# Other orders for the 48 matmuls of an output tile, chosen per stage

### What is the reference?

```python
proj = x @ w_in                                  # 8192 columns, split over the branches and their gates
a_out = (cb * short_conv(cc * ch)) @ w_conv_out  # gated short convolution
b_out = (silu(rg) * groupnorm(retention(q, k, v))) @ w_ret_out
m_out = mem_attention(mq, mk, mv) @ w_mem_out    # mk, mv = mem @ w_mem_kv for the prompt
merged = sum(sigmoid(gate_b + b_gate) * out_b)   # over the three branches
x = layer_norm(ALPHA * x + merged @ w_out)
x = layer_norm(ALPHA * x + square(relu(x @ w_up)) @ w_down)   # 4096 hidden columns
```

### What was edited?

`product` gets an argument `order`, and the helper `steps_of` writes the 48 (k, term, half) steps of a tile in one of six orders: `term` is the order of before (k, term, half innermost); `half` does all 24 steps of half 0 and then all of half 1; `row` does for each k three terms of half 0, then three of half 1; `swap` is `row` with the terms in the order 0, 2, 1; `block` (the last return) takes two k at a time, six steps of half 0 and then six of half 1; `snake` is `term` with the order of the two halves turned round from term to term, so that neighbours of different terms share their half. Each call site names an order per layer. `start` and `stop` are set on the first and the last step of each half. Helpers other than `product` are not touched.

```diff
@@ -520,20 +520,36 @@
         mm = nc.tensor.matmul
         pe.sem_inc(tile_done, RING)
 
-        def product(l, t, half_t, i, hi, lo, nk=KT, wait_k=None, within=None):
+        def steps_of(order, nk):
+
+            terms = range(3)
+            if order == "term":
+                return [(k, n, half) for k in range(nk) for n in terms for half in range(2)]
+            if order == "half":
+                return [(k, n, half) for half in range(2) for k in range(nk) for n in terms]
+            if order == "row":
+                return [(k, n, half) for k in range(nk) for half in range(2) for n in terms]
+            if order == "snake":
+                return [(k, n, (3 * k + n + half) % 2) for k in range(nk) for n in terms for half in range(2)]
+            if order == "swap":
+                return [(k, n, half) for k in range(nk) for half in range(2) for n in (0, 2, 1)]
+            return [(k + j, n, half) for k in range(0, nk, 2) for half in range(2) for j in range(2) for n in terms]
+
+        def product(l, t, half_t, i, hi, lo, nk=KT, wait_k=None, within=None, order="term"):
 
             pe.wait_ge(split_done, l * TILES + t + 1 + RING)
             pe.wait_ge(pair_free[i % 2], l * (TILES // 2) + half_t + 1)
-            n, last = 0, None
-            for k in range(nk):
-                if wait_k is not None:
+            steps, last = steps_of(order, nk), None
+            begun, seen = [False, False], set()
+            for at, (k, n, half) in enumerate(steps):
+                if wait_k is not None and k not in seen:
                     wait_k(k)
-                for w, x in ((w_hi, hi), (w_hi, lo), (w_lo, hi)):
-                    for half in range(2):
-                        last = mm(gp[:, 2 * (i % 2) + half, 0:HALF], w[:, i % 4, k * P:(k + 1) * P],
-                                  x(k, half), start=(n == 0), stop=(n == 3 * nk - 1))
-                    n += 1
-                if within is not None and k == nk // 2 - 1:
+                seen.add(k)
+                w, x = ((w_hi, hi), (w_hi, lo), (w_lo, hi))[n]
+                last = mm(gp[:, 2 * (i % 2) + half, 0:HALF], w[:, i % 4, k * P:(k + 1) * P], x(k, half),
+                          start=not begun[half], stop=all(half != later for _, _, later in steps[at + 1:]))
+                begun[half] = True
+                if within is not None and at == len(steps) // 2 - 1:
                     within()
             last.then_inc(tile_done, 1)
 
@@ -686,7 +702,7 @@
             four_a(l, T_RQK, ks_between=lambda: norm_stats(l - 1, 1, 1) if l else None)
             four_b(l, T_RQK, rot_a)
             for i in range(4, 8):
-                product(l, T_RQK + i, (T_RQK + i) // 2, i, *X)
+                product(l, T_RQK + i, (T_RQK + i) // 2, i, *X, order=("half", "row")[l])
 
             pe.wait_ge(short_in, l + 1)
             with pe.Fori(0, 2) as j:
@@ -867,11 +883,11 @@
 
             pe.wait_ge(b_ready, l * 9 + 9)
             for i in range(4):
-                product(l, T_RO + 4 + i, (T_RO + 4 + i) // 2, i, *B)
+                product(l, T_RO + 4 + i, (T_RO + 4 + i) // 2, i, *B, order=("half", "block")[l])
             for i in range(4):
-                product(l, T_RO + 8 + i, (T_RO + 8 + i) // 2, i, *X)
+                product(l, T_RO + 8 + i, (T_RO + 8 + i) // 2, i, *X, order=("row", "term")[l])
             for i in range(4):
-                product(l, T_RO + 12 + i, (T_RO + 12 + i) // 2, i, *B)
+                product(l, T_RO + 12 + i, (T_RO + 12 + i) // 2, i, *B, order=("snake", "swap")[l])
 
 
             pe.wait_ge(mem_split, l + 1)
@@ -902,7 +918,7 @@
 
             with pe.Fori(0, 4) as j:
                 for i in range(4):
-                    product(l, j * 4 + T_MQ + i, j * 2 + (T_MQ + i) // 2, i, *X)
+                    product(l, j * 4 + T_MQ + i, j * 2 + (T_MQ + i) // 2, i, *X, order=("swap", "half")[l])
 
 
             Z = (tiles_of(b_hi, 0), tiles_of(b_lo, 0))
@@ -910,11 +926,11 @@
 
             def gate_of(n, within=None):
                 t = T_AM + 4 * (n // 2) + n % 2
-                product(l, t, t // 2, n % 2, *X, within=within)
+                product(l, t, t // 2, n % 2, *X, within=within, order=("term", "row")[l])
 
             def out_of(n):
                 t = T_AM + 4 * (n // 2) + 2 + n % 2
-                product(l, t, t // 2, 2 + n % 2, *(Y if n >= KT else Z), nk=4)
+                product(l, t, t // 2, 2 + n % 2, *(Y if n >= KT else Z), nk=4, order=("term", "row")[l])
 
             pe.wait_ge(mq_ready, l * 4 + 4)
             pe.wait_ge(km_ready, l * 8 + 8)
@@ -1034,7 +1050,7 @@
 
 
             for i in range(4):
-                product(l, T_WO + i, (T_WO + i) // 2, i, *M,
+                product(l, T_WO + i, (T_WO + i) // 2, i, *M, order=("term", "half")[l] if i else "term",
                         wait_k=(lambda k: pe.wait_ge(m_ready, l * 8 + k + 1)) if i == 0 else None,
                         within=(lambda: norm_shift(l, 0)) if i == SHIFT_TILES else None)
             closing_four(l, T_WO + 4, 0, *M)
@@ -1086,12 +1102,13 @@
                     four_a(l, T_FF, ks_between=lambda: norm_stats(l, 0, 1))
                     four_b(l, T_FF, relu_a)
                     for i in range(4, 8):
-                        product(l, T_FF + i, (T_FF + i) // 2, i, *X)
+                        product(l, T_FF + i, (T_FF + i) // 2, i, *X, order=("row", "half")[l])
                 else:
                     for p in range(4):
                         seven_products(g, p)
                 for i in range(4 if last else 8):
                     product(l, g * 16 + T_FF + 8 + i, g * 8 + (T_FF + 8 + i) // 2, i, *B,
+                            order=(("row", "half", "row", "snake"), ("block", "swap", "half", "row"))[l][g] if i else "row",
                             wait_k=(lambda k: pe.wait_ge(hid_ready, l * 32 + g * 8 + (k + 1 if first else k // 2 * 2 + 2)
                                                          + 2)) if i == 0 else None,
                             within=(lambda: norm_shift(l, 1)) if last and i == SHIFT_TILES else None)
```

### What did one profiled run look like?

One profiled execution on the slowest core, in us unless ns is written; L12 is line 12 of the kernel. 1 busy time (PEld: TensorE's weight loads), 2 busy tenths in 40 slices (PEclk: granted clock), 3 DMA queues, 4 the chain that ended last, 5 costly groups with the idle time before them and its releaser, 6 DMA issues.

```text
span 2152.7 us, 39042 instructions
## 1 busy us (share of the span) xinstructions
PE 2129.5 (99%) x16164; PEld 2084.6 (97%) x16164; DVE 1060.6 (49%) x1689; ACT 519.5 (24%) x921; POOL 1311.8 (61%) x1533
## 2 busy tenths in 40 slices
PE   8999999999999999999999999999999999999997
PEld 8998999999999999999999989999999999999997
DVE  7156300533368873526791572006423787726257
ACT  3121011032014241414241210200410141514133
POOL 6644557645683948375765446576457748475574
PEclk9999999999999999999999999999999999999999
DMA  5314324234332323222323243342352213222331
GB/s 182 117 59 157 119 97 137 68 109 142 114 99 60 98 80 98 79 79 79 98 73 115 60 159 115 110 125 69 109 177 79 94 54 104 84 79 79 98 97 46
DMA packets 199930, 215.25 MB, mean 100 GB/s; under 512 B 5216, under 2 KB 192608, under 8 KB 199776
## 3 DMA queue, kind: packets, MB, share of 16 engines
q1 hardware_dynamic: 170304, 172.84, 25.6%
q10 hardware_dynamic: 29472, 40.20, 5.5%
HBM read 199.06 MB, written 13.97 MB: 99 GB/s over the span
## 4 chain that ended last, share of the span: by engine, by line
PE 96%; DVE 3%; ACT 0%; DMA 0%; issue 0%; ACTq 0%; DVEq 0%
PE gp L533 53%; PE gp L1056 12%; PE gp L559 8%; PE gp L549 7%; PE qb L639 7%; PE gp L711 4%; PE gp L885 1%; PE gp L897 1%; PE qb L679 1%; PE gp L706 1%; DVE r L2075 1%; DVE x_lo L1586 0%; DVE x_lo L1981 0%; DVE r L1975 0%; DVE r L1972 0%; DVE m_lo L1586 0%
## 5 line engine op out<-in xcount | busy, mean ns | idle before, releaser
L445 POOL TENSOR_TENSOR w_lo<-stage,w_hi 128x256 fp32r<-128x256 f32 x1072 | 870.3, 843 | 93.4 <-ACT w_hi L1140 71.9
L442 POOL TENSOR_SCALAR w_hi<-stage 128x1024 fp32r<-128x1024 f32 (+1 forms) x256 | 271.8, 1062 | 529.6 <-PE gp L533 257.1
L533 PE MATMUL gp<-b_hi,w_hi 128*128 128x288 f32 x1408 | 303.6, 297 | 0.0
L533 PE MATMUL gp<-x_hi,w_hi 128*128 128x288 f32 x1408 | 303.5, 297 | 0.0
L533 PE MATMUL gp<-x_hi,w_lo 128*128 128x288 f32 x1408 | 300.8, 295 | 0.0
L533 PE MATMUL gp<-x_lo,w_hi 128*128 128x288 f32 x1408 | 300.6, 295 | 0.0
L533 PE MATMUL gp<-b_hi,w_lo 128*128 128x288 f32 x1408 | 300.5, 295 | 0.0
L533 PE MATMUL gp<-b_lo,w_hi 128*128 128x288 f32 x1408 | 300.3, 295 | 0.0
L533 PEld LDWEIGHTS gp<-b_hi,w_hi 128*128 128x128 f32 x1408 | 226.4, 188 | 3.5 <-issue 3.1
L533 PEld LDWEIGHTS gp<-x_hi,w_hi 128*128 128x128 f32 x1408 | 226.6, 188 | 2.9 <-issue 2.6
L533 PEld LDWEIGHTS gp<-x_lo,w_hi 128*128 128x128 f32 x1408 | 226.4, 188 | 0.0
(11 more groups left out here) (281 smaller groups left out, 4369.2 us busy)
## 6 DMA issues: line engine op xcount, KB each, us to landing
stage<-in_w_in SPq DMA_DIRECT2D x62, 1024.0 KB, 5.7
stage<-in_w_up SPq DMA_DIRECT2D x32, 1024.0 KB, 5.4
stage<-in_w_down SPq DMA_DIRECT2D x32, 1024.0 KB, 5.2
stage<-in_w_ret_out SPq DMA_DIRECT2D x8, 1024.0 KB, 5.2
stage<-in_w_mem_kv SPq DMA_DIRECT2D x8, 1024.0 KB, 5.2
stage<-in_w_out SPq DMA_DIRECT2D x8, 1024.0 KB, 5.2
s_in_c<-in_ret_state ACTq DMA_DIRECT2D x8, 512.0 KB, 4.5
out_ret_sample<-s_in_c ACTq DMA_DIRECT2D x8, 512.0 KB, 3.6
```

The lines of the kernel that those rows point to most:

```text
L442: nc.gpsimd.tensor_scalar(hi, raw, 1.0, 1.0, ALU.mult, ALU.mult).then_inc(hi_done, 1)
L445: ins = nc.gpsimd.tensor_tensor(lo[:, k:k + 2, :], raw[:, k:k + 2, :], hi[:, k:k + 2, :].bitcast(F32), ALU.subtract)
L533: last = mm(gp[:, 2 * (i % 2) + half, 0:HALF], w[:, i % 4, k * P:(k + 1) * P], x(k, half), start=(n == 0), stop=(n == 3 * nk - 1))
```

### How long did it take before?

| what | value |
|---|---|
| time, median of 3 runs | 2154.86 us (2154.34 to 2154.99) |
| the profiled execution: span from first to last instruction | 2152.7 us |
| the profiled execution's own device time | not listed apart from the span; the median of the runs is 2.2 us above it |
| matmuls, and weight loads | 16164 each |
| of these `product` (L533) | 8832 matmuls |
| mean granted TensorE clock | 0.998 |

### What was expected?

The prediction took TensorE, busy 2129.5 of 2152.7 us, as the bound. Its terms -1.48 + 0.96 + 2.08 + 1.12 = +2.68 us on 2154.86 gave 2157.5 us (+0.12%), range 2155.2 to 2159.5.

### Faster or slower?

Change in run time: +0.12%.

| | median | span of the profiled execution |
|---|---|---|
| before | 2154.98 us (2153.98 to 2155.71, 20 runs) | 2152.7 us |
| after | 2157.77 us (2156.20 to 2158.29, 20 runs) | 2155.5 us |
| ratio | 1.0012, 95% interval 1.0006 to 1.0017 | |

A forecast was written before the change was run, and what follows sets the result against it.

The forecast's parts named there:

- The bound: Whole kernel: TensorE's matmul cost on L533 enters the time one for one; waits cost 0.
- Fast tiles lost: Tiles at 130.0 ns slow down: 8 in half +0.96 us, 13 in row +2.08, 7 in block +1.12.
- `block`: w_down of group 0, layer 1, and 4 slow tiles: 6.40 us a tile, so +1.12 us and 0.
- Saving of half: 37 slow tiles given order half take 6.36 instead of 6.40 us each: -1.48 us.
- row and swap on slow tiles: 75 slow tiles stay at 6.40 us, read from the row sums of L1056: 0.
- The tiles that keep `term`: Four layer 1 tiles behind block tiles keep their pace: 0, down to -0.64 us.
- snake: 7 slow tiles stay at 6.40 us: 0, down to -1.12; sign: layer 0's four tiles take 25.6 or 25.0 us.
- Slow pace only: Rival: new orders on L533 run only at 133.3 ns, half saves nothing: +4.5 us, 2159.3 us; chance 0.17.
- The order means nothing: Rival: on L533 pace depends on how a stage is entered, so fast tiles stay fast: 2154.9 us; chance 0.13.
- A fast pace for alternating orders: Rival: row and swap enter 130.0 ns where term missed it, 75 tiles gain 0.16 us: 2141 us; chance 0.22.

The follow-up runs named there:

- e1: Changed kernel with order term given back to the 28 tiles that ran at 130.0 ns before; 2154.30 us, ratio to before 0.9995.
- e3: Kernel before with a gap of 128 bytes ahead of x_hi, moving all activation buffers behind it; 2159.32 us (one run).
- e10: Kernel before with a gap of 64 bytes ahead of x_hi, orders of before; 2145.31 us (one run).
- e11: Kernel before with a gap of 32 bytes ahead of x_hi; 2161.04 us (one run).
- e8: Changed kernel with snake in all 156 tiles that ran at 133.3 ns before, term in the other 28; 2160.63 us (one run).
- e2: Changed kernel with half in every product but the 28 tiles at 130.0 ns and eight first tiles that wait row by row (term); 2150.53 us, ratio 0.9976.
- e4: Changed kernel with term everywhere but one half tile at the head of each long stage and loop round; 2141.91 us (one run).
- e5: As e4, but loop written out with only its first tile in half, and layer 1's first-stage half tile second; 2140.39 us, ratio 0.9930.
- e6: As e4, but two half tiles in a row at each head; 2153.31 us (one run).
- e7: As e4, but the head tiles do half 1 first and half 0 second; 2153.79 us (one run).
- e12: Orders of e5 (first stage of layer 1 all in term) plus a gap of 64 bytes ahead of x_hi; 2145.60 us, ratio 0.9955.
- e9: Orders of e7 plus a gap of 128 bytes ahead of x_hi; 2157.38 us (one run).

### Why was the prediction right?

*The bound.* That no other engine would pay for or be paid by TensorE's stream held. Waits are the same within 0.4 us, and the differences of the pieces on L549 sum to +2.9 us, where the span grew by 2.8.

*Fast tiles lost.* Forecast 13 x 0.16 + 7 x 0.16 + 8 x 0.12 = +4.16 us, measured +3.97. `row` is exact: group 0 of layer 0 took 76.80, 12 tiles at 6.40. `half` is exact in the first stage: +0.48. That this stage counts as a loss is in part luck, though. It is measured against the 24.96 us of the one trace of before, and `term` took 25.59 or 25.60 there in six of seven later traces (e1); against these `half` would have saved 0.15. `block` was priced too high. In layer 1, 76.45 less four half and one row tile leaves (76.45 - 25.44 - 6.40) / 7 = 6.373 us, where the forecast took 6.40 out of 6.36 to 6.40. e1 shows that group 0, 3.5 us of this term, is the cause of the loss.

*Saving of half.* Forecast -1.48 for 37 slow tiles. The loop of 16 gave -0.62 (forecast -0.64), the two groups of w_down -0.54 (forecast -0.56). e3 shows that the reason given, the place of the moving operand, is right for a shift of 128 bytes; the paces after shifts of 64 and 32 bytes (e10, e11) fit no rule tried here.

*row and swap on slow tiles.* Forecast 0, measured 0.01 us a piece (102.39 for the loop in `swap`). The row sums were the right rows to read. The tiles that keep `term` behind `block` stayed slow, as forecast: 76.68 us for the piece is 4 x 6.373 + 8 x 6.40 within 0.01.

*snake.* Forecast 0, with a lower end only. The prediction's sign for it was 25.6 or 25.0 us for four tiles; 76.82 less four half and four row tiles leaves 25.78. It costs 0.046 us a tile (e8), +0.3 us for seven. The step took `term` as the nearest row and left no room above it. That error and the one in `block` (4 slow tiles at -0.03 as well: 76.68 for 76.80) nearly cancel. So the mechanism held, and that the total came out to 0.1 us is luck. The prediction's own range, 2155.2 to 2159.5, is also slightly wider than its terms give: 2154.86 + 0.5 and + 4.5 are 2155.4 and 2159.4.

*The rivals.* Slow pace only: refuted by the 101.76 of the loop and by e2. The order means nothing: refuted by the same and by e1. The Trainium skill, "TensorE: Matmul & The Clock Gate", section "Back-to-back issue gap", which the prediction put beside this rival, calls its columns / 2.4 + 2.5 ns the gap of an isolated matmul. For a stream of weight loads and matmuls, which this kernel is, it gives measured spacings of about 81 ns at 128 and 131 ns at 512 columns. Both go by the columns alone, and the traces here do not: 288 columns took 132.5 (e2) and 134.3 ns (e8), and 256 columns took 120.0 (before) and 113.4 (e10). A fast pace for alternating orders: right about `term` and wrong about the change. The 0.16 us a tile was there to be had, but `row` and `swap`, which only the changed kernel and e1 have, did not run at 130.0 in either. What opened it was a half tile ahead of `term` (e4, e5), a sequence that the changed kernel has nowhere.

*What stays open.* Which pace `term` takes hangs on the order ahead of it (e4, e6, e7) and on where the buffers lie (e3, e10, e11, e12). That what decides is the matmul of the rhythm at which the order changes is argued from e4, e6 and e9, not shown. What in the chip has that rhythm was not shown. Why the first stages differ from trace to trace is open (e1, e5). No run moved the buffers by 256 bytes, so that places repeat every 256 bytes is assumed, not shown.

### What carries over to other kernels?

When TensorE is the bound, compute the pace of each long piece of its chain to a tenth of a nanosecond; equal code at different paces can be a gain that lies open, here 0.7% (e5) for seven tiles in another order in layer 0, eight in layer 1, and one loop written out. Group totals don't show it. Before reordering matmuls, look at where the moving operand begins, and test a shift of all buffers by 64 and 128 bytes, one line each. The order that is fast at one place need not be at another, so test them together.

### What did the runs show of the hardware?

At 128x128 weights by 288 fp32r columns and a granted clock of 0.998, the mean time per matmul of a long stretch was 130.0 (`term`, fast), 131.7 (half 0 alone), 132.2 (`term`, e10), 132.5 (`half`), 132.8 (`block`), 133.3 (`term`, slow, and `row`) or 134.3 ns (`snake`). At the slow pace of `term` one matmul in four started some 9 ns late (e4). In runs on one half, half 0 took 131.7 ns and half 1, 1152 bytes behind it, 133.3; 128 bytes more swapped the two (e3). Moving the stationary operand by 64 bytes took 256-column matmuls from 120.0 to 117.8 and 113.4 ns (e10). A pace, once entered, held over 15 tiles, 720 matmuls and their wait instructions (e5), and in the loop a single half tile switched it on or off (e4).
